# Moving a router, a normalisation's vectors and a gate's weights around an eight-pair expert loop

**Profiler page.** The page is one execution under the profiler, slowest core; times in us unless marked ns, Lnnn a source line. Parts: engine busy times, 40 slices in busy tenths (PEclk is TensorE's granted clock), DMA queues, the critical chain, the costliest instruction groups (busy, mean ns, idle before and its releaser), DMA issues.

```text
span 1738.6 us, 20110 instructions
## 1 busy us (share of the span) xinstructions
PE 1569.8 (90%) x7834; PEld 933.3 (54%) x7834; DVE 566.6 (33%) x982; ACT 439.4 (25%) x785; POOL 85.5 (5%) x83
## 2 busy tenths in 40 slices
PE   7999999999999988999987988978879979879884
PEld 7999877777788866556423324324224324233241
DVE  4555566666666674333110101101101100110014
ACT  4444455555555453333000000000000000000001
POOL 1100033222000010000000000000000000000001
PEclk9999999999999998999999999999999999999998
DMA  9755644544755542999999999999999999999993
GB/s 303 261 182 180 194 148 150 198 152 151 255 184 181 193 146 103 352 343 348 417 409 416 414 409 419 412 410 421 409 412 419 410 414 417 409 416 415 410 418 140
DMA packets 156694, 540.47 MB, mean 311 GB/s; under 512 B 11297, under 2 KB 14049, under 8 KB 139489
## 3 DMA queue, kind: packets, MB, share of 16 engines
q1 hardware_dynamic: 155056, 533.36, 79.9%
q0 software_dynamic: 1152, 4.24, 0.7%
q10 hardware_dynamic: 432, 2.16, 0.3%
HBM read 537.58 MB, written 2.15 MB: 310 GB/s over the span
## 4 chain that ended last, share of the span: by engine, by line
PE 61%; DMA 24%; SPq 9%; DVE 3%; issue 1%; ACT 1%; POOL 0%; DVEq 0%; ACTq 0%
PE PS L757 28%; DMA ring<-in_w 16%; PE PS L1020 10%; SPq L406 9%; PE PS L736 8%; DMA XL_too<-in_w 7%; PE PS L1007 6%; PE PS L982 4%; PE PS L817 1%; PE PS L838 1%; PE PS L828 1%; PE PS L783 1%; PE PS L1030 1%; PE PS L766 0%; DMA X<-in_x 0%
## 5 line engine op out<-in xcount | busy, mean ns | idle before, releaser
L1111 DVE TENSOR_TENSOR WL<-ring,WH 128x512 fp32r<-128x512 f32 x416 | 290.3, 705 | 255.4 <-ACT WH L482 251.6
L482 ACT CAST WH<-ring 128x512 fp32r<-128x512 f32 x416 | 256.0, 620 | 299.0 <-PE PS L757 209.9
L1007 PE MATMUL PS<-ring,gates 128*64 128x512 f32 x976 | 229.9, 597 | 41.8 <-DMA ring<-in_w 41.8
L757 PE MATMUL PS<-WH,XH 128*128 128x512 f32 x576 | 231.4, 402 | 0.0
L757 PE MATMUL PS<-WH,XL 128*128 128x512 f32 x576 | 225.9, 392 | 0.0
L757 PE MATMUL PS<-WL,XH 128*128 128x512 f32 x576 | 225.7, 392 | 0.0
L1007 PEld LDWEIGHTS PS<-ring,gates 128*64 128x64 f32 x976 | 76.4, 136 | 182.4 <-issue 182.3
L1020 PE MATMUL PS<-ring,gates 128*64 128x512 f32 x640 | 146.6, 601 | 12.6 <-DVE gates L1429 8.4
L757 PEld LDWEIGHTS PS<-WH,XH 128*128 128x128 f32 x576 | 108.9, 189 | 38.8 <-issue 14.1
L1409 DVE TENSOR_TENSOR biasB<-PS,biasB 128x512 f32<-128x512 f32 x64 | 44.1, 689 | 248.6 <-PE PS L1047 248.6
L757 PEld LDWEIGHTS PS<-WH,XL 128*128 128x128 f32 x576 | 108.8, 189 | 23.6
(11 more groups left out here) (200 smaller groups left out, 1583.6 us busy)
## 6 DMA issues: line engine op xcount, KB each, us to landing
ring<-in_w SPq DMA_DIRECT2D x202, 1024.0 KB, 18.6
ring<-in_w_in SPq DMA_DIRECT2D x66, 1024.0 KB, 5.2
XH_too<-in_w SPq DMA_DIRECT2D x58, 1024.0 KB, 18.7
XL_too<-in_w SPq DMA_DIRECT2D x58, 1024.0 KB, 18.5
QKT<-in_w SPq DMA_DIRECT2D x33, 1024.0 KB, 18.2
VB<-in_w SPq DMA_DIRECT2D x33, 1024.0 KB, 18.9
ring<-in_w_o SPq DMA_DIRECT2D x12, 1024.0 KB, 5.0
ring<-in_w_ple_gate SPq DMA_DIRECT2D x12, 1024.0 KB, 5.2
```

The lines of the kernel that those rows point to most:

```text
L482: act.copy(WH[:, n % UBUF, :], slot(k)[:, UNIT * q:UNIT * q + UNIT]).then_inc(wh_ready, 1)
L757: mm = pe.matmul(ps[:, t, :], a, b, start=(first and q == 0 and i == 0), stop=(last and q == 3 and i == 2), skip_group_check=True)
L1007: mm = pe.matmul(PS[SLOTS * e:SLOTS * e + SLOTS, (B_H1, B_H3)[m] + f, :], XG[:, 2 * c + q, SLOTS * e:SLOTS * e + SLOTS], slot_kn(k, FF)[:, ...
L1111: dve.tensor_tensor(WL[:, n % UBUF, :], slot(k)[:, UNIT * q:UNIT * q + UNIT], WH[:, n % UBUF, :].bitcast(F32), ALU.subtract).then_inc(wl_r ...
```

**Starting point.**

| what | value |
|---|---|
| time, median of 3 runs | 1740.33 us (1739.88 to 1741.27) |
| the profiled execution | 1740.7 us, span 1738.6 us |
| busy: PE, DVE, ACT | 1569.8, 566.6, 439.4 us |
| moved by DMA | 540.47 MB, mean 311 GB/s |
| chain that ended last | PE 61%, DMA 24%, SPq 9%, DVE 3% |

**Task.**

```python
h = x @ w_in[i]                      # projections, then two attentions ya, yb
merged = jax.nn.sigmoid(ga) * (ya @ w_pa[i]) + jax.nn.sigmoid(gb) * (yb @ w_pb[i])
x = layer_norm(ALPHA * x + merged @ w_o[i], ln1_g[i], ln1_b[i])
xt = x.reshape(T, D)
combine = grouped_top2_combine(xt, w_router, b_router)   # softmax, best group, top 2
for e in range(N_EXPERTS):
    he = jax.nn.silu(xt @ w1[i, e]) * (xt @ w3[i, e])
    moe = moe + combine[:, e:e + 1] * (he @ w2[i, e])
ple = jax.nn.sigmoid(x @ w_ple_gate[i]) * (p[i] @ w_ple[i])
x = layer_norm(ALPHA * x + moe + ple, ln2_g[i], ln2_b[i])
```

**Change tried.**

- Router: w_router times ln1's gain (gWR) is applied to the unnormalised sum z = ALPHA*x + merged @ w_o, panel by panel between w_o's chunks. The logits are then rstd times that product, plus shift times the column sums of gWR, plus the column sums of w_router times ln1's bias, on VectorE.
- ln1's vectors: X keeps the normalised sum without gain and bias. They are applied as the gathered tokens are copied out of PSUM, and once more to make ALPHA*x1 in acc. The transposes of that, for the gate, stand in the first pair's up-projections.
- w_ple_gate and w_ple leave their places. Each of the pairs 2 to 5 takes four chunks of w_ple_gate and half a chunk of w_ple (18 units), between its second eight up-projections; these pairs are unrolled, and the loop holds the last three.
- Slots: 18 slots take the first 18 expert chunks, the first of them loaded beside w_pa, w_pb and w_o. Eight of the slots are lent: ten go on for the gated pairs, twelve for the loop. ln1's vectors come by two broadcasts of 1 MB around the first pair's start.
- Rows: a partition of a w1 or w3 chunk takes two neighbouring rows of HBM, 8 KB in one piece, and tokens' features are taken at a stride of two to match.
- The activation tables are loaded ahead by small activations into a spare tile.

```diff
-N_KVA, N_Q, N_V, N_G, N_M, N_PLE, N_O = 2, 24, 8, 32, 16, 2, 16
-N_PG = 4 * NP_
+N_KVA, N_Q, N_V, N_G, N_M, N_O = 2, 24, 8, 32, 16, 16
...
+GATED = 4
...
+GATE_UNITS = 16 + 2
+U_MOE = 4 * K_MOE
...
+def expert_items():
+    items = []
+    for pair in range(1 + GATED):
+        for c in range(PAIR):
+            items.append(("e", pair, c))
+            u = c // 2
+            if pair >= 1 and c % 2 == 1 and u in (8, 10, 12, 14):
+                items.append(("g", pair - 1, (u - 8) // 2))
+                if u == 14:
+                    items.append(("p", pair - 1))
+    return items
...
+FIRST_SLOTS = [14, 15, 6, 7, 8, 9, 10, 11, 12, 13, 2, 3, 4, 5, 0, 1, 16, 17]
+LENT = (10, 11, 12, 13, 14, 15, 16, 17)
+def item_slots():
+    slots, before = [], []
+    free = [(s, None) for s in FIRST_SLOTS]
+    for n in range(N_ITEMS + 2 * PAIR):
+        s, b = free[n]
+        slots.append(s)
+        before.append(b)
+        if n >= len(LENT + (0,) * 10) or s not in LENT:
+            free.append((s, n))
+        if n < N_ITEMS and ITEMS[n] == ("p", GATED - 1):
+            free += [(10, "x1"), (11, "x1")]
+    return slots, before
...
+        slot_at += [wide(QKT[:, 16:24, :]), wide(VB[:, :, :]), wide(QKT[:, 0:8, :]), wide(QKT[:, 8:16, :])]
         slot_at += [wide(XH32[:, 0:8, :]), wide(XH32[:, 8:16, :]), wide(XL32[:, 0:8, :]), wide(XL32[:, 8:16, :])]
+        slot_at += [wide(biasB[:, 0:8, :]), wide(biasB[:, 8:16, :]), wide(WH32[:, :, :]), wide(WL32[:, :, :])]
...
+            def expert_chunk(pair, c):
+                m, q, e = c // (2 * W1C), c // 2 % W1C, c % 2
+                expert = bass.ds(pair * 2 + e, 1)
+                if m < 2:
+                    return (w1, w3)[m][0][expert, 2 * P * q:2 * P * (q + 1), :].rearrange("e (p k) n -> p e (k n)", k=2)
+                return w2[0][expert, P * q:P * (q + 1), :].rearrange("e (k p) n -> p (e k) n", p=P)
...
+                        if k == K_M + 7:
+                            sp.wait_ge(y_ready, 32)
+                            sp.dma_start(WR.rearrange("q (c i) e -> q c (i e)", i=2),
+                                         w_router.rearrange("(c p i) e -> p c (i e)", p=P, i=2)).then_inc(rows_in, 16)
+                            sp.dma_start(gb_rows[0:8, :], ln1_g[0].rearrange("(c x) -> c x", c=8)).then_inc(rows_in, 16)
+                            sp.dma_start(gb_rows[8:16, :], ln1_b[0].rearrange("(c x) -> c x", c=8)).then_inc(rows_in, 16)
+                            sp.dma_start(pnat[:, :, :], p[0, 0].rearrange("(t q) c -> q t c", q=P)).then_inc(p_in, 16)
+                            sp.dma_start(slots, square[:, 3 * P:]).then_inc(p_in, 16)
+                        if K_M + 8 <= k < K_M + 12:
+                            load_item(k - K_M - 8)
+                        if K_M + 13 <= k < K_M + 15:
+                            if k == K_M + 13:
+                                sp.wait_ge(lo_ready, H_Y + 4)
+                            load_item(k - K_M - 9)
...
-            for c in range(N_PLE):
-                load(k, rows(w_ple[0], 0, 2, 1024 * c, 1024), 1024)
...
-                if m < 2:
-                    return (w1, w3)[m][0][expert, 2 * P * q:2 * P * (q + 1), :].rearrange("e (k p) n -> p (e k) n", p=P), FF
...
+                    if K_O + 8 <= k < K_O + 12:
+                        if k == K_O + 8:
+                            sp.wait_ge(units_used, 4 * K_O)
+                        load_item(k - K_O - 2)
+            assert k == K_MOE
+            for n in range(10, 16):
+                sp.wait_ge(wl_ready, 4 * (K_MOE - RING + n - 9))
+                load_item(n)
...
+            for n in range(16, 18):
+                load_item(n)
+            def ln1_half(h):
+                c = slice(h * (D // 2), (h + 1) * (D // 2))
+                sp.dma_start(g1h, ln1_g[:, c].partition_broadcast(P).rearrange("p a d -> p (a d)")).then_inc(gb_in, 16)
+                sp.dma_start(b1h, ln1_b[:, c].partition_broadcast(P).rearrange("p a d -> p (a d)")).then_inc(gb_in, 16)
+            sp.wait_ge(z_used, NP_)
+            ln1_half(0)
+            for n in range(18, 24):
+                load_item(n)
+            sp.wait_ge(x1_ready, 1)
+            ln1_half(1)
+            for n in range(24, N_ITEMS):
...
-            with sp.Fori(0, NPAIR - 1) as i:
+                    sp.dma_start(slot_kn(K_MOE + N_ITEMS + c, CW), expert_chunk(pair, c)).then_inc(weights_in[ITEM_SLOT[N_ITEMS + c]], 16)
+            sp.wait_ge(units_used, U_MOE + GATED * GATE_UNITS)
+            sp.dma_start(g2, ln2_g.partition_broadcast(P).rearrange("p a d -> p (a d)")).then_inc(ln2_in, 16)
+            sp.dma_start(b2, ln2_b.partition_broadcast(P).rearrange("p a d -> p (a d)")).then_inc(ln2_in, 16)
+            with sp.Fori(GATED, NPAIR - 1) as i:
...
+            def z_high(j, half):
+                act.wait_ge(z_ps, j + 1)
+                if j >= 1:
+                    act.wait_ge(z_used, j)
+                else:
+                    act.wait_ge(wr_lo, 1)
+                    act.wait_ge(c12_ready, 1)
+                act.copy(wide(ZH[:, 2 * half:2 * half + 2, :]), PS[:, 4 + half, :]).then_inc(z_hi, 1)
...
+            def gathered_copy(it, ahead, bank):
+                for b in (0, 2):
+                    act.wait_ge(gathered, it(4, 4 * ahead + b + 1))
+                    for k in range(4 * b, 4 * b + 4):
+                        last = act.activation(XG[:, k, :], PS[:, bank + b, P * (k % 4):P * (k % 4) + P], ACT.Identity,
+                                              bias=bT[:, k:k + 1], scale=gT[:, k:k + 1])
+                    last.then_inc(xg_act, 1)
...
+            def turn_z(j):
+                pe.wait_ge(ev_dve, P_O + j + 1 + (j == NP_ - 1))
+                if j >= 1:
+                    pe.wait_ge(z_lo, 2 * j)
+                for b in range(4):
+                    c0 = PANEL * j + 2 * P * (b // 2)
+                    for t in range(TT):
+                        c = 2 * P * (b % 2) + P * t
+                        mm = pe.transpose(PS[:, 4 + b // 2, c:c + P], X[:, t, c0 + b % 2:c0 + 2 * P:2], ident[:, :])
+                mm.then_inc(z_ps, 1)
+            def router(j):
+                for b in range(4):
+                    pe.wait_ge(z_lo, 2 * j + b // 2 + 1)
+                    k = 4 * j + b
+                    pe.matmul(PS[0:2 * NE, 6, 0:SEQ], WR2[:, k, :, :].rearrange("q a e -> q (a e)"), ZH[:, b, :],
+                              start=(k == 0), stop=False, skip_group_check=True)
+                    mm = pe.matmul(PS[0:NE, 6, 0:SEQ], WR2[:, k, 0, :], ZL[:, b, :],
+                                   start=False, stop=(k == KT - 1), skip_group_check=True)
+                mm.then_inc(z_used, 1)
...
+                    if j >= 1 and c == 0:
+                        turn_z(j - 1)
+                    if j >= 1 and c == 2:
+                        router(j - 1)
+            turn_z(NP_ - 1)
+            router(NP_ - 1)
...
+            def ple_gate(j, c):
+                tokens_at(U_MOE + GATE_UNITS * j + 4 * c, 4, PS[:, 4:6, :], 4 * c, c == 0, c == 3)
+            def ple(j):
+                tokens_at(U_MOE + GATE_UNITS * j + 16, 2, PS[:, 6:8, :], 0, True, True, p_block)
...
-                        mm = pe.matmul(o[:, k, :], X[:, t, P * k:P * k + P], OH[:, t, :, :].rearrange("q e s -> q (e s)"),
+                        mm = pe.matmul(o[:, k, :], X[:, t, 2 * P * (k // 2) + k % 2:2 * P * (k // 2 + 1):2],
+                                       OH[:, t, :, :].rearrange("q e s -> q (e s)"),
                                        start=(k % 4 == 0 and t == 0), stop=(t == TT - 1), skip_group_check=True)
-                    if k % 8 == 7:
+                    if k % 4 == 3:
...
+            def pair_steps(it, pair):
                 first = it is FIRST
+                panel = pair - 1 if pair else None
                 if not first:
                     pe.wait_ge(ct_ready, it(1, 0))
-                pe.wait_ge(xg_act, it(1, 1))
                 for u in range(UPS):
-                    if u == 4:
-                        pe.wait_ge(xg_dve, it(1, 1))
-                    up(it, u // W1C, u % W1C)
-                    if first and u >= PG_AHEAD:
-                        ple_gate(u)
+                    if u in (0, 4):
+                        pe.wait_ge(xg_act, it(2, 1 + u // 4))
+                    if u in (2, 6) or (u == 0 and not first):
+                        pe.wait_ge(xg_dve, it(2, 1 + u // 4))
+                    up(it, pair, u // W1C, u % W1C)
                     if not first and u < 8:
                         spread(it, u)
+                    if first and u in (12, 14):
+                        h = (u - 12) // 2
+                        pe.wait_ge(x1_ready, h + 1)
+                        if h == 0:
+                            pe.wait_ge(xg_dve, 2)
+                        for g in range(4 * h, 4 * h + 4):
+                            if h == 1:
+                                pe.wait_ge(lo_ready, H_X1 + g - 3)
```

(202 more changed lines are left out.)

365 lines of the change are left out of this document (156 added, 209 removed).

**Forecast.** The stream of expert weights sets the end: it starts at 676, its 387 chunks take 968 us to 1644, the 32 us tail gives 1676, and 2 us for each of four gated pairs gives 1684 us, range 1666 to 1706.

**Outcome.** The kernel now needs 3.3% less time.

The changed kernel takes 1682.7 us (median of 4 runs, 1682.41 to 1684.59) against 1740.71 us (4 runs, 1739.88 to 1741.27): ratio 0.9669, 95% interval 0.9653 to 0.9686. That is 58.0 us less. The profiled execution took 1684.59 us with a span of 1682.8 us.

The account below looks back on a forecast made before the run.

Parts of the forecast that it names:

- The start: From w_o's end to the first up-projection: 628 + 5 + 6 + 23 = 662 us, with 18 chunks in place.
- The slots that are lent once: After the first up-projection: loads go on about 7 us later, slots lent once cost another 7; stream starts at 676.
- The rate: Stream of 387 chunks of 1.05 MB from 676: at 419 GB/s for all, 968 us, ending at 1644.
- The gated pairs: Four pairs, 130 us of TensorE against 131 of DMA: with ten slots this leaks, 2 us added for each.
- The other side: Gated pairs bound by TensorE with stalls, stride slowing gathers: 15 us more in each of four, 1744; slower: 0.04.

**Why the prediction was right.**

The prediction was 1684 us, 1666 to 1706, and the kernel takes 1682.7.

**The main cause.** The end is set by the stream of expert weights, 403 MB, which came at 414 GB/s in the loop pairs before and at 422 in those after. The change lets this stream start sooner, keeps it from being held back, and makes it faster. TensorE's busy time did not change (1569.8 and 1569.9 us). Of the 55.8 us by which the profiled span shrank, 19.2 lie ahead of the first up-projection (681.8 to 662.6) and 36.5 between it and the last chunk (1024.8 us before, 988.3 after); what follows takes 32 us in both. The parts, each taken back or tried by itself:

| part | measured |
|---|---|
| first pair's start, 681.8 to 662.6 us | held back by 23 us in the changed kernel: 24 us more |
| gate's products away from the first pair | two thirds of them left out of the kernel before: 18 us less; left out of the changed kernel: nothing |
| w1 and w3 in 8 KB rows | back in 4 KB rows: 17 us more |
| 18 chunks already beside w_pa, w_pb and w_o | issued only after w_o: 8 us more; nothing, where the first pair also starts 20 us later |

These overlap and are no sum. Moving the gate's chunks was not undone alone in the changed kernel, so its share of the 58 us is argued from the two runs in its line. The number of slots was not varied either.

**The start.** The prediction put the first up-projection at 662, with 5 us for transposes and router products beside w_o, 6 for the last panel, and 23 for the routing and the gather. It came at 662.6, and these three parts took 6.2, 5.3 and 22.9 us. What left the chain was x1's application, x1's transposes and w_ple: in the kernel before 30.5 us lay between w_o's end (628.2) and the logits' copy (658.7).

**The slots that are lent once.** The prediction took off 7 us until the second up-projection frees the first of the reused slots, and another 7, an estimate, for the slots that are lent once. The stream moved nothing from 662.5 to 669.6 and 260 GB/s from 680 to 690; up to the first down-projection at 728.6 it moved 338 GB/s, which against 419 is 12.8 us lost in place of these 14. A third gap was not foreseen: in the first pair's down-projections SyncE waited up to 11.5 us for TensorE, which did the gather (734.0 to 741.8) between two of them, to free a slot before it could issue the next chunk. Windows of the changed kernel there (window, length, busy PE, PEld, DVE, ACT, POOL, clock, DMA share, GB/s):

```profile
736.00:740.00 4.00, 4.00 (x36) 4.00 (x36) 1.37 (x4) 1.58 (x5) 0.00 (x0) 1.00 1.03 426
740.00:744.00 4.00, 4.00 (x28) 2.45 (x28) 1.37 (x4) 1.43 (x4) 0.00 (x0) 1.00 0.72 293
744.00:748.00 4.00, 4.00 (x22) 1.34 (x20) 0.00 (x0) 0.00 (x0) 0.00 (x0) 1.00 0.41 106
748.00:752.00 4.00, 4.00 (x20) 1.15 (x16) 0.00 (x0) 0.00 (x0) 0.00 (x0) 1.00 1.01 426
```

From 740 to 748 about half of what 422 GB/s would have moved is missing, 4 us.

**The rate.** From two stretches of the kernel before, 424 GB/s where w2 came in 8 KB rows and 409 where w1 and w3 came in 4 KB rows, the prediction took 419 for all. The loop pairs run at 422 and the gated ones, which carry the gate's chunks in 2 KB rows, at 418. On the rate the Trainium skill, "DMA: Bandwidth & Descriptors", "Where 436 GB/s comes from", names 435 GB/s as the ceiling of the ports into SBUF and about 358 as the HBM limit for each core, and says that the second binds for transfers from HBM. This trace holds 421 to 422 GB/s over 360 us of reads from HBM with one core running. That lies under the first figure, which agrees, and above the second, which does not bind here.

**The gated pairs.** The step that was partly wrong: the prediction set 130 us of TensorE against 131 of DMA, said that such a balance leaks, and added 2 us for each of four pairs. The size was right, the reason was not. With 13 us of TensorE's work taken out, a gated pair still took 131.5 to 132.8 us at 418 GB/s; they run at what the stream gives, and ten slots are enough to carry the bunched gate products. So the term was right in size by luck. The sum without it was 1676, and the profiled span was 1682.8. Counted as transfer time lost against 419 GB/s, the differences were these: 4.4 us from 728.6 to 861, nearly all of it the gap from 740 to 748, 1.3 in the other three at 417 to 418 GB/s, and 2.6 from 1618 on, where 386 GB/s were moved and TensorE worked without a pause; against that, the loop pairs at 421 to 422 gave back 2.3, and the first pair lost 1.2 less than was taken off. That is 4.8 us. The start came 0.6 us later than forecast, about 0.4 MB more was moved (1.2 us), and the rest is rounding.

**The other side.** The way to 1744 us was that gated pairs are bound by TensorE with stalls, and that the stride of two slows the gathers, 15 us in each of four pairs. The stride's cost was 0.4 us for each gather of 64 matmuls (7.74 us against 7.34 in plain order), and the pairs were not bound by TensorE. It was not far off, though: in the gated pairs TensorE was busy 128.3 to 129.8 of 131.4 to 133.0 us.

**What to carry to other kernels.**

Where a stream of weights sets the end, a change is worth what it does to the stream: count the time in which it stands still or runs under its rate, stage by stage, and put other work only where the stream runs at its full rate. Here TensorE's work was free there, with up to 129.8 us of it in pairs of 131.4 to 133.0, and it cost in the stretch that TensorE filled. Slots that are filled ahead of a serial stretch were worth only what could not be loaded within it, 8 us for 18 chunks. A stretch that is 23 us shorter was worth 24 us with the slots full by its end and 16 where they were not, so the two are to be planned together.

**What the runs showed of the hardware.**

- Chunks of 1 MB in 8 KB rows for each partition came at 422 GB/s over a whole loop pair. With two thirds of the chunks in 4 KB rows and the rest in 8 KB rows it was 413 to 414, and in a stretch of 4 KB rows alone 409. Over the whole kernel this was 17 us.
- The gather reads the tokens' features at a stride of two fp32. Its 64 matmuls took 7.74 us against 7.34 in plain order, 5% more. The Trainium skill, "SBUF — State Buffer", the note on cachelines in "Door 1: The DMA port swizzle", says that a stride is free as long as two accesses fall in one 16-byte line, as they do here; the measured 0.4 us says that it was nearly free, not wholly. Most of the gathers lie beside transfers, where 0.4 us costs nothing at the end. The first stands in the serial stretch ahead of the first pair, and the last where TensorE works without a pause, so these two can cost up to 0.4 us each. The rows of the kernel after, then of the one with 4 KB rows and plain order, from the chain of waits:

```profile
1382.99 7.74 PE PS L1038 x64
```

```profile
1392.55 7.34 PE PS L1039 x64
```
